# Expert products of a mixture-of-experts layer: the transposes of a step's FF rows at another place of TensorE's order

### What is the reference?

```python
def ec_moe(h, w_router, w_gate, w_up, w_down):
    ...
    xs = ht[idx]                                  # the rows that each expert chose
    a = jnp.einsum('ecd,edf->ecf', xs, w_gate)
    u = jnp.einsum('ecd,edf->ecf', xs, w_up)
    y = jnp.einsum('ecf,efd->ecd', jax.nn.silu(a) * u, w_down) * gates[..., None].astype(h.dtype)
    out = jnp.zeros((t, d), h.dtype).at[idx.reshape(-1)].add(y.reshape(-1, d))
    return out.reshape(b, n, d)
```

### What does the change do?

`down` is split into `down_context` (psP) and `down` (psS). The transposes of step s no longer stand between the halves of step s+1 but in step s itself, behind the context down products of step s-1 and ahead of its latent down products. VectorE now also waits for the down products of step s-1 to be done before it overwrites hid for step s.

```diff
-                    def down(e, i):
+                    def down_context(e, i):
                         s = STEPS * e + i
                         if i == 0:
                             pe.wait_ge(f_y, e)
                         pe.wait_ge(f_hc, s + 2)
...
+
+                    def down(e, i):
+                        s = STEPS * e + i
                         pe.wait_ge(f_hl, s + 1)
                         for f in range(2):
                             pe.wait_ge(f_dlo, 2 * s + f + 1)
...
                             gate_up(odd, i, q, 0)
-                            if not start:
-                                hidden_rows(s - 1)
                             if X_AT <= i < X_AT + NK and not last:
...
                             gate_up(odd, i, q, 1)
                             gate_up_context(odd, i)
                             if not start:
+                                down_context(*before(e, i))
+                            hidden_rows(s)
+                            if not start:
                                 down(*before(e, i))
 
                     experts(pe, body)
-                    hidden_rows(STEPS * E - 1)
+                    down_context(E - 1, STEPS - 1)
                     down(E - 1, STEPS - 1)
...
                     def hidden(s):
                         both = psT[:, 0:2 * P].rearrange("p (f c) -> p f c", f=2)
                         dve.wait_ge(f_sgc, s + 1)
+                        dve.wait_ge(f_e, s + 1)
                         dve.tensor_copy(hid[0][:], both).then_inc(f_hh, 1)
```

### What did one profiled run look like?

One profiled execution on the slowest core, in us unless ns is written; L12 is line 12 of the kernel. 1 busy time (PEld: TensorE's weight loads), 2 busy tenths in 40 slices (PEclk: granted clock), 3 DMA queues, 4 the chain that ended last, 5 costly groups with the idle time before them and its releaser, 6 DMA issues. The chain is left out here.

```text
span 2898.5 us, 62292 instructions
## 1 busy us (share of the span) xinstructions
PE 2721.1 (94%) x25225; PEld 2209.0 (76%) x25225; DVE 1865.0 (64%) x2641; ACT 1389.5 (48%) x1808; POOL 300.7 (10%) x425
## 2 busy tenths in 40 slices
PE   5899998989499999999999999999999999999993
PEld 1789998878377777777777777777777777777772
DVE  4244332243777777777777777777777777777773
ACT  4222221143255555555555555555555555555552
POOL 1144343030000000000000000000000000000002
PEclk9899999999699999999999999999999999999996
DMA  9411112134397897969798796979779796978864
GB/s 370 143 38 31 34 34 79 63 116 157 136 326 253 281 303 239 335 230 337 247 301 276 251 331 226 333 247 321 256 252 331 236 339 231 320 255 280 288 230 162
DMA packets 484544, 667.96 MB, mean 230 GB/s; under 512 B 14736, under 2 KB 421216, under 8 KB 481248
## 3 DMA queue, kind: packets, MB, share of 16 engines
q1 hardware_dynamic: 476640, 643.53, 65.1%
q0 software_dynamic: 7680, 20.98, 2.9%
HBM read 632.47 MB, written 31.98 MB: 229 GB/s over the span
## 5 line engine op out<-in xcount | busy, mean ns | idle before, releaser
L1645 DVE TENSOR_TENSOR wA_lo<-rawA,wA_hi 128x2048 fp32r<-128x2048 f32 x352 | 805.6, 2289 | 130.5 <-ACT wA_hi L1577 130.5
L1577 ACT ACTIVATE wA_hi<-rawA 128x2048 fp32r<-128x2048 f32 x352 | 655.6, 1907 | 6.7 <-issue 5.4
L1584 ACT ACTIVATE wD_hi<-rawD 128x1024 fp32r<-128x1024 f32 x352 | 353.5, 1052 | 619.4 <-PE psS L1521 619.4
L1651 DVE TENSOR_TENSOR wD_lo<-rawD,wD_hi 128x1024 fp32r<-128x1024 f32 x352 | 415.7, 1222 | 357.1 <-ACT wD_hi L1584 357.0
L1483 PE MATMUL psL<-wA_hi,X_hi 128*128 128x512 f32 x1408 | 566.5, 402 | 8.0 <-DVE wA_lo L1645 8.0
L1483 PE MATMUL psL<-wA_hi,X_lo 128*128 128x512 f32 x1408 | 553.1, 393 | 0.0
L1483 PE MATMUL psL<-wA_lo,X_hi 128*128 128x512 f32 x1408 | 549.6, 390 | 0.0
L1491 PEld LDWEIGHTS psC<-rawA,Xc 128*32 128x32 f32 x11264 | 296.7, 110 | 62.0 <-issue 62.0
L1491 PE MATMUL psC<-rawA,Xc 128*32 128x128 f32 x11264 | 344.0, 274 | 0.0
L1483 PEld LDWEIGHTS psL<-wA_hi,X_hi 128*128 128x128 f32 x1408 | 265.2, 188 | 58.9 <-DVE wA_lo L1645 8.8
L1483 PEld LDWEIGHTS psL<-wA_hi,X_lo 128*128 128x128 f32 x1408 | 264.6, 188 | 57.5
(11 more groups left out here) (268 smaller groups left out, 3525.0 us busy)
## 6 DMA issues: line engine op xcount, KB each, us to landing
rawA<-in_w_gate SPq DMA_DIRECT2D x176, 1024.0 KB, 6.3
rawA<-in_w_up SPq DMA_DIRECT2D x176, 1024.0 KB, 9.1
rawD<-in_w_down SPq DMA_DIRECT2D x176, 1024.0 KB, 9.6
wm<-in_w_mod SPq DMA_DIRECT2D x24, 1024.0 KB, 8.8
raw<-in_w_in SPq DMA_DIRECT2D x32, 192.0 KB, 2.5
acc<-x SPq DMA_DIRECT2D x10, 512.0 KB, 2.8
xn<-xn SPq DMA_DIRECT2D x10, 512.0 KB, 3.1
xf<-acc SPq DMA_DIRECT2D x10, 512.0 KB, 8.8
```

What stands on the lines that cost most here:

```text
L1577: act.activation(wA[0][:, slot(odd, i, half), :, :], rawA[:, i % RA, half * 4:half * 4 + 4, :], ACT.Copy).then_inc(f_ahi, 1)
L1584: act.activation(wD[0][:, f, :], rawD[:, i % RD, f, :], ACT.Copy).then_inc(f_dhi, 1)
L1645: dve.tensor_tensor(wA[1][:, at, :, :], rawA[:, i % RA, half * 4:half * 4 + 4, :], wA[0][:, at, :, :].bitcast(F32), ALU.subtract).then_inc ...
L1651: dve.tensor_tensor(wD[1][:, f, :], rawD[:, i % RD, f, :], wD[0][:, f, :].bitcast(F32), ALU.subtract).then_inc(f_dlo, 1)
```

### How long did it take before?

| what | us |
|---|---|
| median of three runs | 2897.41 (2894.98 to 2899.61) |
| the profiled execution, its own time | 2900.32 |
| its span in the trace | 2898.5 |
| TensorE matmul (PE) busy | 2721.1 (94%) |
| TensorE weight load (PEld) busy | 2209.0 (76%) |
| VectorE (DVE) busy | 1865.0 (64%) |
| ScalarE (ACT) busy | 1389.5 (48%) |

### What happened to the run time?

Change in run time: -0.58%.

The change makes the kernel faster by 0.58%: 2881.62 us (2880.33 to 2883.34, six runs) against 2898.05 us (2894.98 to 2899.61, six runs), a ratio of 0.9942 with a 95% interval of 0.9932 to 0.9951. The profiled execution took 2880.33 us.

The account below looks back on a forecast made before the run. TensorE was taken to bound the expert steps; the transposes' 0.33 us saved between the halves and paid again at the new place summed to zero, giving 2896 us, range 2886 to 2906.

Parts of the forecast that it names:

- TensorE bounds the steps, and only what it executes counts.: Expert steps: TensorE is busy for all 140 us of a stretch; only what it executes or a new wait changes time.
- Taking the transposes out from between the halves gives back 0.33 us.: Between the gate|up halves: the three transposes of hL and cC cost 0.33 us, saved by moving them.
- leaving and re-entering costs nothing beyond 0.33: Between the halves: breaking the gate|up products costs nothing beyond the 0.33 us of the three transposes.
- 0.33 us is what they should cost at the new place, net zero.: Ahead of the latent down products: transposes cost 0.33 us there too and meet the drain in those products' stead.
- The strongest way to the other side: the transposes fill part of the drain, 0.05 us a step, 2888 us.: Drain ahead of latent down products: transposes fill part of it, 0.05 us in 176 steps, 9 us; faster 0.27.
- hL and cC are ready in time, and VectorE's added wait costs nothing.: New place: hL and cC ready 0.72 and 0.45 us early; VectorE's wait asks for products ScalarE already awaits.

### Why the prediction failed: the same transposes cost less behind a drain

The forecast was no change, 2896 us within 2886 to 2906; the kernel took 2881.62. **The main cause: the three transposes of a step, which cost 0.33 to 0.38 us among the gate|up products, cost 0.24 us behind the context down products.** There TensorE has to start up anew anyway, behind a drain in which its weight load sits idle for 0.41 us. By the start times the transposes take that start-up over from the first latent product at a lower price (0.049 us a step), and the products behind come back to their pace sooner (0.039 us). That the place does it is shown: three idle transposes put there in the old kernel, with all else as it was, lengthened the stretch from the first context down product to the next step's first gate|up product from 3.871 to 4.111 us, by the same 0.240 us as the change did; the real ones put behind the latent down products, where no drain stands, gave 2903.4 us and no gain (2898.35 before).

- *TensorE bounds the steps, and only what it executes counts.* Right about the engine: it is busy for 140 of 140 us before and after. But the start-ups and the uneven distances between products count as busy too: the same 25225 matmuls took 2721.1 us of it before and 2702.4 after, so the order of the work was worth time with nothing removed. The freed ScalarE, which then waited 70.8 us for context products in a stretch of 600 us where it had waited 28.7, was worth nothing without the place: the kernel with the transposes behind the latent down products had just this slack and was slower than before by 0.17% (0.08 to 0.27).
- *Taking the transposes out from between the halves gives back 0.33 us.* Right in the 120 steps where a transpose of the next expert's rows stays there: 6.025 to 5.691 us where it is one. In the other 56 steps the products are now unbroken, and it was 0.380 us (5.912 to 5.532). The sentence "leaving and re-entering costs nothing beyond 0.33" measured only the distance to the next product. The ten products behind a break run at a varying distance of 0.224 to 0.236 us before they come back to 0.227, which adds 0.05 us. Worth 56 times 0.046, 2.6 us of the gain.
- *0.33 us is what they should cost at the new place, net zero.* This is the step that failed. The forecast saw the drain and said that the transposes would meet it in the latent product's stead; it took the price of that meeting to be the same for both. It is not. Behind the drain the second weight load followed the first by 0.108 us with the latent products, and follows it by 0.059 with the transposes; the start of the second product or transpose is later by as much, which is read here as a load that nothing hides. And the products behind settle sooner: above 12 times 0.227 us they lost another 0.066 us before and 0.027 after. Three transposes of 0.109 less 0.049 less 0.039 make 0.239 us, the measured 0.240 to rounding. In 176 steps the first saving is worth 8.6 us and the second 6.9, together 15.5 of the 19.0 us that the steps gained by their medians (in the runs it was 16.4).
- *The strongest way to the other side: the transposes fill part of the drain, 0.05 us a step, 2888 us.* The direction was right, the mechanism not: the drain is as long as before, 0.41 us, and the transposes stand behind it; what shrinks is what comes after. The 0.05 us had no row behind it, so that it equals the 0.049 us of the start-up is luck; the other 0.039 us was left out. The trace of before already had the sign: two latent products took 0.58 us behind the drain (1508.03 to 1508.61) where two take 0.46.
- *hL and cC are ready in time, and VectorE's added wait costs nothing.* Right: hL ended 1.27 us and cC 0.45 us ahead of the first transpose in the step shown (1509.12 and 1509.94, against 1510.39). Between 900 and 2800 us TensorE waited for hL once, for 2.6 us, and between 800 and 2900 us no wait of VectorE ahead of hid is seen.

The pace in one step without a transpose of the next rows shows the break and its settling. The timeline of TensorE before, whose start times go 0.31, 0.23, 0.24 and 0.22 apart behind the transposes:

```profile
1548.85 0.39 PE L1500 MATMUL psT<-ident,hL 128*128 128x128 f32 x2
1549.07 0.27 PE L1502 MATMUL psT<-ident,cC 128*128 128x128 f32 x1
1549.10 0.47 PE L1483 MATMUL psL<-wA_hi,X_hi 128*128 128x512 f32 x1
1549.41 0.40 PE L1483 MATMUL psL<-wA_lo,X_hi 128*128 128x512 f32 x1
1549.64 0.40 PE L1483 MATMUL psL<-wA_hi,X_lo 128*128 128x512 f32 x1
1549.88 0.39 PE L1483 MATMUL psL<-wA_hi,X_hi 128*128 128x512 f32 x1
1550.10 0.39 PE L1483 MATMUL psL<-wA_lo,X_hi 128*128 128x512 f32 x1
```

And after, at the same point of a step, where they stay at 0.22 to 0.23:

```profile
1539.37 0.39 PE L1483 MATMUL psL<-wA_hi,X_lo 128*128 128x512 f32 x1
1539.60 0.39 PE L1483 MATMUL psL<-wA_hi,X_hi 128*128 128x512 f32 x1
1539.82 0.39 PE L1483 MATMUL psL<-wA_lo,X_hi 128*128 128x512 f32 x1
1540.05 0.39 PE L1483 MATMUL psL<-wA_hi,X_lo 128*128 128x512 f32 x1
```

What stays open: why the pace needs some ten products to settle, and why it settles sooner behind three transposes. The last distances are the same in every kernel that was run, whatever VectorE and ScalarE do beside it (0.224, 0.231, 0.236, 0.228, 0.232, 0.231, then 0.227 us), and only the place at which the products enter this row differs. Behind the drain and three transposes they enter it at 0.224; without transposes 0.240, 0.235, 0.233 and 0.236 stand ahead of it, and with a fourth transpose 0.229, 0.233 and 0.236. So the number of transposes matters beside the place. Unbroken streams have none of it; no run took it apart.

### What carries over to other kernels?

In this kernel a short operation cost TensorE less where it has to start up anyway than in the middle of a stream of equal products: three transposes were 0.24 us behind a switch of the array's tiling and 0.33 to 0.38 us elsewhere. When a change moves work on a saturated engine, price it at both places as the whole stretch from one fixed product to another, with the products behind it, and not by its own distance. Times this small count when they are paid in every step: 0.1 us in 176 steps was 16 us of 2898.

### What did the runs show of the hardware that was not expected?

- Behind the drain, the second weight load of 128 columns follows the first by 0.059 us where the loads are fp32 and serve transposes, and by 0.108 us where they are fp32r and serve products (medians of all steps). The load rows themselves read longer, 0.14 us for fp32 and 0.19 for fp32r. The 0.108 us is close to what the Trainium skill states in "TensorE: Matmul & The Clock Gate", LDWEIGHTS, that a load takes its columns divided by 1.2 in ns, 107 for 128. For the fp32 transposes the measured distance is little over half of that, and the measurement decides.
- One transpose between fp32r products costs more than its own slot: 0.159 us where it takes 0.109 (5.691 and 5.532 us of gate|up products with and without it).
- With three more transposes a step TensorE's weight load sat idle for 1.35 to 1.69 us six times, one turn of the loop over two experts apart, 9.5 us in all, with no wait of the program to end it; with one more a step such spells were at most 0.4 us. The kernel after has a single one, of 1.4 us, near the end of the steps.
